# Moving the queries' bias of the score tiles from TensorE matmuls to VectorE additions in PSUM, with quartered reciprocals

**Trace summary.** The page is one execution under the profiler, slowest core; times in us unless marked ns, Lnnn a source line. Parts: engine busy times, 40 slices in busy tenths (PEclk is TensorE's granted clock), DMA queues, the critical chain, the costliest instruction groups (busy, mean ns, idle before and its releaser), DMA issues.

```text
span 3722.0 us, 64234 instructions; the slowest of 8 cores (3700.0 to 3722.0 us)
## 1 busy us (share of the span) xinstructions
PE 3420.4 (92%) x23104; PEld 1873.3 (50%) x23104; DVE 1659.5 (45%) x2192; ACT 1232.2 (33%) x1980; POOL 1082.8 (29%) x940
## 2 busy tenths in 40 slices
PE   4679779696969999999999999999999999999998
PEld 3444536353544664646465564646465544444443
DVE  4435151423333425165646555565646544333333
ACT  5545142423333425242232414132231400133333
POOL 0005041323223325142332415142332533222222
PEclk8789989898989999999999999999999999999999
DMA  6422311222222112223323232322323466612221
GB/s 188 147 77 49 54 34 31 43 41 43 43 42 39 35 38 48 45 60 82 93 48 107 56 86 63 93 74 68 101 52 94 135 205 197 220 63 97 91 93 74
DMA packets 122662, 302.38 MB, mean 81 GB/s; under 512 B 43464, under 2 KB 69968, under 8 KB 111184
## 3 DMA queue, kind: packets, MB, share of 16 engines
q1 hardware_dynamic: 67216, 196.45, 15.8%
q0 software_dynamic: 19808, 76.65, 12.5%
q10 hardware_dynamic: 35328, 25.17, 2.1%
HBM read 320.87 MB, written 80.22 MB: 108 GB/s over the span
## 4 chain that ended last, share of the span: by engine, by line
PE 82%; DVE 6%; ACT 4%; DMA 4%; issue 3%; POOL 0%; DVEq 0%; ACTq 0%; SPq 0%; POOLq 0%
PE psR L699 15%; PE psR L605 13%; PE psR L616 12%; PE psO L735 6%; PE psS L716 6%; PE psS L720 6%; PE psS L814 6%; PE psS L804 3%; PE psO L856 3%; PE psR L856 3%; DMA arena<-pos_all 2%; PE psR L804 2%; PE psR L667 1%; PE psR L624 1%; DMA arena<-CS_s 1%
## 5 line engine op out<-in xcount | busy, mean ns | idle before, releaser
L929 POOL TENSOR_TENSOR arena<-arena 128x512 f32<-128x512 f32 (+3 forms) x576 | 762.9, 1324 | 450.6 <-ACT arena L1059 231.5
L699 PE MATMUL psR<-hT,arena 128*128 128x512 bf16 x3072 | 775.4, 381 | 0.0
L605 PE MATMUL psR<-hT,arena 128*128 128x512 bf16 x3072 | 675.6, 381 | 16.2 <-DVE arena L1266 15.9
L1315 DVE TENSOR_TENSOR arena<-arena 128x512 f32<-128x512 f32 (+3 forms) x576 | 399.6, 694 | 500.2 <-ACT arena L1059 254.9
L605 PEld LDWEIGHTS psR<-hT,arena 128*128 128x128 bf16 x3072 | 299.7, 98 | 385.7 <-issue 35.9
L735 PE MATMUL psO<-arena 128*128 128x512 bf16 (+3 forms) x1280 | 342.5, 349 | 160.9 <-ACT arena L1059 134.8
L616 PE MATMUL psR<-arena,hT 128*128 128x128 bf16 x8192 | 474.5, 221 | 1.1 <-DVE arena L1266 0.5
L616 PEld LDWEIGHTS psR<-arena,hT 128*128 128x128 bf16 x8192 | 470.1, 99 | 6.3 <-issue 2.4
L699 PEld LDWEIGHTS psR<-hT,arena 128*128 128x128 bf16 x3072 | 292.1, 98 | 335.2 <-issue 32.1
L716 PE MATMUL psS<-arena 128*128 128x512 bf16 (+3 forms) x1280 | 438.7, 348 | 1.1 <-ACT arena L985 1.1
L720 PE MATMUL psS<-arena,identb 128*128 128x512 bf16 (+1 forms) x1216 | 424.0, 351 | 0.0
(11 more groups left out here) (129 smaller groups left out, 3189.2 us busy)
## 6 DMA issues: line engine op xcount, KB each, us to landing
arena<-x_all SPq DMA_DIRECT2D x48, 1024.0 KB, 5.0
arena<-w_main POOLq DMA_DIRECT2D x96, 512.0 KB, 6.1
arena<-CS_s SPq DMA_DIRECT2D x96, 512.0 KB, 4.0
SG_s<-arena SPq DMA_DIRECT2D x128, 128.0 KB, 1.9
arena<-SG_s SPq DMA_DIRECT2D x16, 1024.0 KB, 8.1
out<-arena ACTq DMA_DIRECT2D x16, 1024.0 KB, 3.9
WO_s<-w_o POOLq DMA_DIRECT2D x16, 512.0 KB, 12.1
PG_s<-w_pg POOLq DMA_DIRECT2D x16, 512.0 KB, 14.0
```

The source lines that it names most:

```text
L605: ins = e.matmul(pk[:], lhsT=wb[:, c, :], rhs=hT[w][:, c, tt * 512:(tt + 1) * 512], start=(c == 0), stop=(c == NCH - 1))
L699: ins = e.matmul(pk[:], lhsT=wb[:, c, :], rhs=hT[1][:, c, tt * 512:(tt + 1) * 512], start=(c == 0), stop=(c == NCH - 1))
L929: e.tensor_tensor(out=accP[:, c0:512], in0=accP[:, c0:512], in1=PT[N % 3][:, 0, c0:512], op=ALU.add).then_inc(p_acc, 1)
L1315: e.tensor_tensor(out=acc[:, c0:512], in0=acc[:, c0:512], in1=PT[N % 3][:, 1, c0:512], op=ALU.add).then_inc(v_acc, 1)
```

**Timings so far.**

- runs: 3720.32, 3879.38, 4225.99 us (median 3879.38)
- profiled execution: 3723.6 us, span of its slowest core 3722.0 us
- spans of the 8 cores: 3700.0 to 3722.0 us, mean granted clock 0.967 to 0.970
- TensorE (PE) busy: 3420.4 us, 92%
- VectorE (DVE) busy: 1659.5 us, 45%
- ScalarE (ACT) busy: 1232.2 us, 33%
- GpSimd (POOL) busy: 1082.8 us, 29%

**Computes.**

```python
def fox_attention(q, k, v, logf):
    # logit[t,s] = q_t.k_s/sqrt(hd) + sum_{s<j<=t} log f_j, causal
    c = lax.cumsum(logf, axis=2)
    ...
        logits = jnp.einsum('bhqd,bhsd->bhqs', q_c, k).astype(jnp.float32) * scale
        logits = logits + (c_c[..., None] - c[:, :, None, :])
        mask = spos[None, :] <= t_c[:, None]
        logits = jnp.where(mask[None, None], logits, -jnp.inf)
        w = jax.nn.softmax(logits, axis=-1).astype(v.dtype)
        return jnp.einsum('bhqs,bhsd->bhqd', w, v)
```

**Change tried.** The per-step bias matmuls of the forgetting heads are gone. The sums of the queries are written to DRAM once, and for each head one row is read back, broadcast over the 128 partitions, into `biasM`. VectorE adds it to both score tiles of a step, in place in PSUM, before the exponential; its addition for step n+1 stands ahead of its accumulation for step n. The exponential waits for this addition instead of the matmul. The clearing of `biasM` moves to the start of head 8. For all 16 heads the reciprocal of a tile's denominators (512 columns) is cut in four of 128 columns; for the first three tiles of a head they follow the accumulations of four successive steps.

```diff
@@ -149,6 +149,7 @@
     PG_s = dint("PG_s", [NCH, 128, D])
     UP_s = dint("UP_s", [2, 128, D])
     MT_s = dint("MT_s", [16, 128, 16, 128])
+    CH_s = dint("CH_s", [8, T])
 
     es = ExitStack()
 
@@ -280,6 +281,10 @@
     d_w = [sem("d_w%d" % i) for i in range(3)]
     d_pos = sem("d_pos")
     d_css = sem("d_css")
+    d_chs = sem("d_chs")
+    d_ch = sem("d_ch")
+    v_cq = sem("v_cq")
+    p_zero = sem("p_zero")
     d_cs = [sem("d_cs%d" % i) for i in range(2)]
     d_gts = [sem("d_gts%d" % i) for i in range(2)]
     d_sgs = [sem("d_sgs%d" % i) for i in range(2)]
@@ -412,6 +417,15 @@
         e.wait_ge(v_bank, freed(("fT", 3)))
         e.wait_ge(v_chat, 4)
         e.dma_start(out=past, in_=c_past).then_inc(d_past, 16)
+        e.dma_start(out=CH_s, in_=biasM[32:40, :]).then_inc(d_chs, 16)
+        e.wait_ge(d_chs, 16)
+
+        def query_sums(a):
+
+            if a > 0:
+                e.wait_ge(v_cq, 40 * a)
+            e.dma_start(out=biasM, in_=CH_s[a:a + 1, :].broadcast_to([128, T])).then_inc(d_ch, 16)
+
 
         def tables(a):
 
@@ -464,6 +478,8 @@
             e.dma_start(out=sgl[n % 2], in_=SG_s[n]).then_inc(d_sgl[n % 2], 16)
 
         for a in range(NA):
+            if is_fox(a):
+                query_sums(a)
             if not is_fox(a):
                 for m in range(2, 4):
                     rotary(12 * (a - NH) + m)
@@ -707,7 +723,7 @@
             t, i = STEPS[n]
             c0 = max(0, i - 4 * t) * 128
             diag = i >= 4 * t
-            masked = is_fox(a) or t > 0
+            masked = not is_fox(a) and t > 0
             pS = S[N % 2]
             if N >= 2:
                 e.wait_ge(a_P, N - 1)
@@ -716,8 +732,7 @@
                 ins = e.matmul(pS[:, w, c0:512], lhsT=K[:, i, w, :], rhs=Q[:, q0 + c0:q0 + 512],
                                start=True, stop=not masked)
                 if masked:
-                    row = 32 + a if is_fox(a) else i
-                    ins = e.matmul(pS[:, w, c0:512], lhsT=identb[:, row:row + 1].broadcast_to([128, 128]),
+                    ins = e.matmul(pS[:, w, c0:512], lhsT=identb[:, i:i + 1].broadcast_to([128, 128]),
                                    rhs=biasM[:, q0 + c0:q0 + 512], start=False, stop=True)
                 if diag:
                     ins = e.matmul(pS[:, w, c0:c0 + 128], lhsT=identb[:], rhs=tri[:, w, :], start=False, stop=True,
@@ -895,8 +910,7 @@
                 e.dma_start(out=UP_s[c], in_=w_up[c]).then_inc(d_cast, 16)
 
         e.wait_ge(d_ident, 16)
-        e.tensor_copy(out=identb[:], in_=ident32[:])
-        e.memset(biasM, 0.0).then_inc(p_setup, 1)
+        e.tensor_copy(out=identb[:], in_=ident32[:]).then_inc(p_setup, 1)
         e.dma_start(out=wfb[:], in_=w_f).then_inc(d_wf, 16)
         load_weights(0)
         load_weights(1)
@@ -915,6 +929,9 @@
             load_weights(6 * a + 4)
             load_weights(6 * a + 5)
             casts(a)
+            if a == NH:
+                e.wait_ge(v_cq, 40 * NH)
+                e.memset(biasM, 0.0).then_inc(p_zero, 1)
             for n in range(40):
                 N = 40 * a + n
                 t, i = STEPS[n]
@@ -1029,6 +1046,7 @@
 
             key = ("selT", a, half)
             e.wait_ge(pe_bank, at(key))
+            e.wait_ge(p_zero, 1)
             e.activation(out=biasM[0:16, 512 + half * 768:512 + (half + 1) * 768],
                          in_=R[RING[key] % 3][:].bitcast(BF16)[0:16, 0:768], func=AF.Copy, scale=NEG * ROOT_HD).then_inc(a_bank, 1)
 
@@ -1048,7 +1066,10 @@
             N = 40 * a + n
             t, i = STEPS[n]
             c0 = max(0, i - 4 * t) * 128
-            e.wait_ge(pe_S, N + 1)
+            if is_fox(a):
+                e.wait_ge(v_cq, N + 1)
+            else:
+                e.wait_ge(pe_S, N + 1)
             if N >= 3:
                 e.wait_ge(pe_PV, N - 2)
                 e.wait_ge(v_acc, N - 2)
@@ -1206,8 +1227,6 @@
                 e.tensor_tensor(out=lc[w], in0=lc[w], in1=off4[w].unsqueeze(2).broadcast_to([8, 4, 128]),
                                 op=ALU.add).then_inc(v_c, 1)
             e.wait_ge(v_c, 2 * (tt + 1))
-            if tt == 0:
-                e.wait_ge(p_setup, 1)
             e.tensor_scalar(out=biasM[32:40, tt * 512:(tt + 1) * 512], in0=lf[1], scalar1=-ROOT_HD, scalar2=None,
                             op0=ALU.mult).then_inc(v_chat, 1)
 
@@ -1299,6 +1318,18 @@
             e.tensor_tensor(out=selb.rearrange("p (j b) -> p j b", b=16), in0=s3, in1=past[:, 1, 4:16, :],
                             op=ALU.mult).then_inc(v_selb, 1)
 
+        def add_sums(a, n):
+
+            N = 40 * a + n
+            t, i = STEPS[n]
+            c0 = max(0, i - 4 * t) * 128
+            if n == 0:
+                e.wait_ge(d_ch, 16 * (a + 1))
+            e.wait_ge(pe_S, N + 1)
+            e.tensor_tensor(out=S[N % 2][:, :, c0:512], in0=S[N % 2][:, :, c0:512],
+                            in1=biasM[:, t * 512 + c0:t * 512 + 512].unsqueeze(1).broadcast_to([128, 2, 512 - c0]),
+                            op=ALU.add).then_inc(v_cq, 1)
+
         def accumulate(a, n):
             N = 40 * a + n
             t, i = STEPS[n]
@@ -1327,11 +1358,17 @@
                 e.wait_ge(v_GT, tile)
             e.tensor_tensor(out=on, in0=O[:], in1=zs[t % 2], op=ALU.mult).then_inc(v_on, 1)
 
-        def finish_tile(a, t):
+        def finish_tile(a, t, part):
+
             tile = 4 * a + t
             key = ("den", a, t)
-            e.wait_ge(pe_bank, at(key))
-            e.reciprocal(out=accD[tile % 2], in_=R[RING[key] % 3][:]).then_inc(v_bank, 1)
+            if part == 0:
+                e.wait_ge(pe_bank, at(key))
+            c0, c1 = part * 128, part * 128 + 128
+            ins = e.reciprocal(out=accD[tile % 2][:, c0:c1], in_=R[RING[key] % 3][:, c0:c1])
+            if part < 3:
+                return
+            ins.then_inc(v_bank, 1)
             e.wait_ge(v_bank, freed(key))
             e.wait_ge(v_on, tile + 1)
             if a == NA - 1:
@@ -1369,24 +1406,31 @@
                     w, tt = half_tile(u)
                     rotate(12 * m + u, ("K", a, u), K[:, 4 * tt:4 * tt + 4, w, :])
                     if u == 1:
-                        finish_tile(a - 1, 3)
+                        for part in range(4):
+                            finish_tile(a - 1, 3, part)
                 means(m)
                 for t in range(4):
                     rotate(12 * m + 8 + t, ("Q", a, t), Q[:, t * 512:(t + 1) * 512].rearrange("p (i k) -> p i k", k=128))
                 choose(a)
             elif a > 0:
-                finish_tile(a - 1, 3)
+                for part in range(4):
+                    finish_tile(a - 1, 3, part)
                 if a <= 4:
                     tables(a)
+            if is_fox(a):
+                add_sums(a, 0)
             for n in range(40):
+                if is_fox(a) and n + 1 < 40:
+                    add_sums(a, n + 1)
                 accumulate(a, n)
                 for f in range(12):
                     if FILL_END[f] == n - 1:
                         fill(a, f)
                 if n - 1 in TILE_END:
                     close(a, TILE_END.index(n - 1))
-                if n in (7, 17, 26):
-                    finish_tile(a, (7, 17, 26).index(n))
+                for t in range(3):
+                    if 0 <= n - (7, 17, 26)[t] < 4:
+                        finish_tile(a, t, n - (7, 17, 26)[t])
         close(NA - 1, 3)
 
         for n in range(16):
@@ -1394,7 +1438,8 @@
             for tt in range(4):
                 u = 4 * n + tt
                 if u == 1:
-                    finish_tile(NA - 1, 3)
+                    for part in range(4):
+                        finish_tile(NA - 1, 3, part)
                 for which, dst in ((1, tb), (0, ta)):
                     e.wait_ge(pe_ya, 2 * u + 2 - which)
                     if u >= 2:
```

**After the run.** Change in run time: +3.3%.

The kernel became slower: 1.0327 times the time of before, 95% interval 1.022 to 1.0434. The profiled execution took 3828.84 us, with a span of 3827.3 us on its slowest core, against 3722.0 us: +105.3 us.

What follows compares the result with a forecast made beforehand. TensorE bounded the old kernel, busy 89.56 of 92 us in a late head's attention; VectorE would become the bound. 3722 + 90 - 10 gave a little over 3800 us, bubbles made it 3805, range 3745 to 3875.

Steps and rivals of the forecast that it cites:

- an attention of 102 to 104 us in each late forgetting head: Attention of a late forgetting head: VectorE becomes the bound, and with waits between instructions 92 us grows to 102 to 104.
- 14.5 us of matmuls a head: TensorE in a forgetting head: removed additions of queries' sums, 68 full-width matmuls' worth at 0.213 us, 116 us in eight heads.
- additions of 1.22, 0.95, 0.68 and 0.42 us: VectorE in a forgetting head: 40 additions on two tiles at once, 1.22 us at 1024 columns, narrower ones less, together 42 us.
- 93 us of VectorE's work in 92: Attention of a late forgetting head: with the additions VectorE's busy time becomes 93 us in the same 92, before any gap.
- pipeline bubbles: Whole kernel: they push the forecast from a little over 3800 us to 3805.
- eight heads, each as a late one: Attention of the eight forgetting heads: the growth from 92 to 102 to 104 us each adds 90 us.
- heads 0 to 4 grow less: Heads one to four start with a stall and then a 0.58 clock; TensorE's savings count more there, about -5 us.
- quartered reciprocals in the other heads: Other heads: quarters replace lumps of 3.35 us, but TensorE waits little for VectorE there, so at most -5 us.

**Why the prediction was right in its direction, and which terms of its sum failed.**

**The cause.** VectorE's additions cost about 205 us and the matmuls that they replace were worth about 98: with neither, the kernel took 3623.8 us, with the additions 3828.8, with the matmuls 3722. The additions stand in the loop from scores to exponential to values to the next scores, and in VectorE's program order with all its other work. A full step without other work is balanced: addition 1.224 us plus accumulation 0.68 us is 1.90 us, TensorE's nine full matmuls take 1.94, and the trace shows steps of 1.94 us there. Whatever else VectorE does then goes on top, or holds TensorE. Step by step (start to start of the exponentials, in us) head 5 is 25.6 us longer with the additions than with neither; the last column is the kernel after with the old tile closed (its denominators summed, its output read out of PSUM) ahead of the next addition at two of the three tile changes:

| steps of head 5 | before | with neither | after, with additions | more than with neither | old tile closed first |
|---|---|---|---|---|---|
| tile changes (5, 6, 13, 14, 24 to 26) | 20.1 | 17.7 | 26.4 | 8.6 | 19.0 |
| steps with reciprocals and gates (8 to 11, 16 to 22, 27 to 33) | 41.4 | 34.9 | 49.1 | 14.2 | 49.4 |
| all others | 29.6 | 25.0 | 27.8 | 2.8 | 29.1 |

The second line is VectorE at its limit: four successive steps of 2.63, 2.54, 2.89 and 2.58 us with VectorE busy throughout. The first is order: the product that frees the output bank stands behind two additions of 1.23 us, and TensorE is held up to 4.4 us. Three runs tell order and latency from the amount. With the old tile closed ahead of the next addition at two of the three changes, the same work took 28 us less (3800.5 us), and the gain in head 5 lies in the first line. With each addition cut in two, VectorE was as busy as with whole additions (85.4 us in head 5, against 85.5) and the kernel took 35 us less (3794.1 us), since the first exponential started earlier; here the second line fell to 46.3 us and the third to 25.9, while the first did not fall (27.7). With whole reciprocals VectorE spent less on them (3.35 us a tile against 3.75) and the kernel took 38 us more (3866.9 us).

**What was right.** The prediction expected VectorE to become the bound and an attention of 102 to 104 us in each late forgetting head; the late heads, 5 to 7, took 102.9 to 104.1 us. The parts it was built of were near: 14.5 us of matmuls a head (13.4 us came free with nothing put in), additions of 1.22, 0.95, 0.68 and 0.42 us (1.224, 0.946, 0.689, 0.420), 42 us a head (42.4). The sizes came from reading that a tensor addition costs the same per column from PSUM as from SBUF. The Trainium skill, "VectorE: DVE Perf Modes", section "Why PSUM operands drop a tier", says that a PSUM operand leaves fp32 work at the plain rate; by that rule the trace agrees, with 0.688 us for 512 columns in PSUM beside 0.684 us in SBUF.

**The way there was partly wrong.** The prediction reckoned with 93 us of VectorE's work in 92 and small gaps. VectorE was busy only 86.4 of 104 us and idle 17. The 93 adds durations of single instructions to a busy time, and those of neighbours overlap: the instruction behind an addition of 1.23 us starts 1.13 us after it, and in the 103.2 us of attention of head 5 the durations sum to 92.4 us where VectorE is busy 85.5. Of the 17 us of idle time 9 lie in the tile changes, where the order holds everything; the prediction called this "pipeline bubbles" and gave it some 3 us in the whole kernel. One error covered the other, so it is in part luck that the attention came out at 103 us.

**The steps that failed are terms of the sum.** The prediction added 90 us for eight heads, took off 5 for the early heads and 5 for the quartered reciprocals, and put 3 for bubbles: 83 us. Measured, on the same terms:

| term | predicted | measured |
|---|---|---|
| eight heads, each as a late one | +90 | +100.2 (8 x 12.53) |
| heads 0 to 4 grow less | -5 | -7.5 |
| quartered reciprocals in the other heads | -5 | 0 |
| wait ahead of head 8 | none | +6.9 |
| the rest | +3 | +5.7 |
| sum | +83 | +105.3 |

- The eight heads: the 102 to 104 us were set against an attention of 92 us, and by the same measure it was 90.8 to 91.1. So a late head grew by 12.1 to 13.3 us and not by 10 to 12.
- The early heads: the size came out, the reason did not. TensorE's savings were to count more there. With the matmuls gone and nothing put in, heads 1 to 4 gained 12.7 to 14.3 us and heads 5 to 7 13.4 or 13.5: the same. With the additions heads 1 to 4 grew by 8.6 to 14.0 us, on average less than the late ones. They had been at the half clock for 4 to 7 us each before, the late ones not at all, and gained less of it (9.7 us against 13.7); whether that is the reason, no run shows.
- The quartered reciprocals were to bring up to 5 us in the other heads. The block-sparse heads 9 to 15 took 89.4 to 90.2 us before and 89.4 to 90.3 after: nothing. Behind the additions, in the forgetting heads, they are worth some 38 us, which the prediction did not see either.
- Not seen, +6.9 us ahead of the attention of head 8. The clearing of the bias table was moved to GpSimd's instructions at the start of head 8, behind a weight load that waits until the last projection has gone through. ScalarE, which writes the block choice into that table, waited 8.9 us for it, and TensorE 7.1 us. Rows of the waits from 1750 to 1840 us:

```profile
ACT arena L1050 <- POOL arena L934: 8.9, 1, 8.9
...
PE psS L738 <- ACT arena L1013: 7.1, 1, 7.1
```

  That an earlier place for the clearing brings it back was not tried.
- The sum was 3805 us and the profiled execution took 3828.8. The range of 3745 to 3875 us holds it, and does not hold the median of all six runs, 4059.3 us.

**The clock.** At tile changes the granted clock fell: head 5 shows 0.89 from 1322 to 1328 us and 0.55 in the next 6 us, behind a wait of 4.35 us. With the product moved forward the wait there was 2.68 us and the clock stayed at 1.00. The half level covered 114 us of the eight attentions, 28 before. It follows the stalls, and alone it is not the cause: when TensorE got its old amount of work back, the clock in head 5 rose to 0.98 and attention was still 105.4 us. What the half clock alone costs was not isolated; the 86 us more of it are worth 43 us at most (an estimate from these times), and part of what the earlier closing gained may be the clock, whose half level fell from 13.7 to 3.4 us in head 5.

**TensorE's freed time was worth little once the additions were there.** With the score matmuls issued twice, which restores the 116 us, the kernel took 3861.0 and 3868.8 us, 32 to 40 more; TensorE had 14.5 us more work a head, and attention in heads 5 to 7 grew by 2.5 us.

**Open.** How much of the cost is VectorE's bare amount of work. Taking the accumulation down to 16 columns removed only 8 us a head of VectorE's time (0.436 us each instead of 0.860, because GpSimd's accumulations ran beside most of them) and gave 4.4 us of attention and 24 us in the kernel, so the amount has a part, but no run took away enough of it to give its share. How much of VectorE's time in the long steps is the slowing beside GpSimd, told below, was not tried either.

**What to carry to other kernels.**

An engine's busy share does not tell what it costs to put it into a loop: VectorE had 41 us free in 92, the additions needed 42, and they cost 26 us a head against 13 saved. When work moves from the bounding engine onto one that another stage waits for, add up that engine's work per step beside the step time of the other, and then look at the few places where something urgent (here the product that frees an output bank) stands behind the new work in program order. Such a place, and the size of the first piece on which the next engine waits, can be worth much at the same work: closing the old tile first gave 28 us and halving the additions 35 us, while VectorE stayed as busy. And do not add durations of single instructions to a busy time: take the time from start to start.

**What the runs showed of the hardware.**

- VectorE's additions with both inputs in SBUF took longer when they ran beside GpSimd's accumulations, and those with one input in PSUM did not. In the kernel after (400 to 1760 us of its trace) an accumulation of 512 columns took 0.68 us where none of GpSimd's accumulations or copies ran beside it (54 of 168) and 0.945 on average where one did (up to 1.63). One cut to 16 columns took 0.165 us without (48 of 147) and 0.57 with (up to 1.07). The additions of 1024 columns in PSUM took 1.23 and 1.22 us. So narrowing such an accumulation saves less than its columns. No run took GpSimd's work away; that it is the cause is read from where the two lie in the trace.
- Durations of neighbouring VectorE instructions overlap: an addition of 1.23 us is followed 1.13 us after its start.
- An exponential of 512 columns took 0.688 us with a bias per key and 0.597 without.
- A reciprocal of 128 columns took 0.938 us, one of 512 3.35 us: about 6.3 ns a column, (3351 - 938) / 384, against about 1.04 ns of an addition, (1224 - 689) / 512. Four quarters cost 0.40 us more than the whole.
- Queues in program order made the difference at tile changes. The Trainium skill, "PSUM — Partial Sum Buffer", section "Engine vs sequencer instructions", calls the queues of ScalarE, VectorE and GpSimd strictly first in, first out; the trace agrees: in a tile change of head 5 after, the product that frees the output bank starts at 1327.65 us, 3.9 us after the addition of 1323.79 us, behind all that stands between them, and TensorE is held 4.35 us for it.
